# Index projections on unnormalised rows, a stationary small projection and reordered key copies in a hybrid decoder step on one core

## What was changed

1. **Index chunks on X.** The gain g1 is multiplied into the weights: VectorE scales each block of WIX in place (`s_wixg`), and TensorE multiplies it with the unnormalised X. The factor of each row is a factor of each column of the result, and VectorE multiplies it on when it copies a chunk out of PSUM (`index_out`), in place of ScalarE's copy. The first two chunks are made together, block by block. Between blocks 5 and 6, and 6 and 7, three matmuls with the ones take the row sums of SUMSQ, in which VectorE has added up the eight squares; they replace the 24 matmuls of L482. WIX is loaded in four parts, alternating with the four of X. XN is still made, after the exits of the first two chunks.
2. **Small projection.** Blocks of WSM (16 columns) are stationary and XN moves. Block k writes PSUM partitions 32 (k % 4) onward, so four partial sums stand side by side; ScalarE copies them out, and ten matmuls with a 0/1 selector add them and turn them the way they were.
3. **Waits and order.** The load of CM also waits until TensorE has read X for the last time. The first keys are transposed and copied before the head weights are formed; the wait for CM moves to the first combination. In the rounds VectorE copies the first keys of round j + 1 before the scores of round j.

```diff
                 for q in range(4):
                     sp.dma_start(X[:, 2 * q:2 * q + 2, :], a["X"][:, 2 * q:2 * q + 2, :]).then_inc(s_x[q], 16)
-                sp.dma_start(WIX, a["WIX"]).then_inc(s_wix, 16)
-                sp.dma_start(WSM, a["WSM"]).then_inc(s_wix, 16)
+                    sp.dma_start(WIX[:, 2 * q:2 * q + 2, :], a["WIX"][:, 2 * q:2 * q + 2, :]).then_inc(s_wix[q], 16)
+                sp.dma_start(WSM, a["WSM"]).then_inc(s_wsm, 16)
                 sp.dma_start(WB[0], a["WG"][0]).then_inc(s_load[0], 16)
                 sp.wait_ge(s_xn, KD)
+                sp.wait_ge(s_full[0], 2)
+                sp.wait_ge(s_full[1], 3)
                 sp.dma_start(CM, a["COMB"]).then_inc(s_cmd, 16)
...
+                def row_sums(c0, t0, n):
+                    return pe.matmul(BK[6 + c0 // 512][:, c0 % 512:c0 % 512 + n], C("ONES"), SUMSQ[:, t0:t0 + n], start=True, stop=True)
                 for k in range(KD):
-                    pe.wait_ge(s_sq, k + 1)
-                    for t0, n in TOKENS:
-                        last = pe.matmul(PP[0][:, t0:t0 + n], C("ONES"), STG[k % 2][:, t0:t0 + n], start=(k == 0), stop=(k == KD - 1))
-                    last.then_inc(s_sqmm if k < KD - 1 else s_full[0], 1)
-                uses[0] = 1
-                pe.wait_ge(s_wix, 32)
+                    pe.wait_ge(s_x[k // 2], 16)
+                    pe.wait_ge(s_wixg, k + 1)
+                    for c in range(2):
+                        for t0, n, c0 in THIRDS:
+                            last = pe.matmul(PP[(c + 1) % 2][:, c0:c0 + n], WIX[:, k, c * P:(c + 1) * P], X[:, k, t0:t0 + n],
+                                             start=(k == 0), stop=(k == KD - 1))
+                        if k == KD - 1:
+                            last.then_inc(s_full[(c + 1) % 2], 1)
+                    if k == KD - 3:
+                        pe.wait_ge(s_sqa1, KD - 1)
+                        row_sums(0, 0, 512)
+                        row_sums(512, 512, 512).then_inc(s_sqmm, 1)
+                    if k == KD - 2:
+                        pe.wait_ge(s_ln1, 1)
+                        row_sums(0, SEQ, NS).then_inc(s_sqmm, 1)
+                uses[:] = [1, 1]
+                for c in range(2, 5):
+                    project((c + 1) % 2, KD, lambda k: WIX[:, k, c * P:(c + 1) * P], lambda k: X[:, k, :])
+
+                pe.wait_ge(s_wsm, 16)
                 pe.wait_ge(s_xn, KD)
-                for c in range(5):
-                    project((c + 1) % 2, KD, lambda k: WIX[:, k, c * P:(c + 1) * P], lambda k: XN[:, k, :])
+                pe.wait_ge(s_free[0], uses[0])
+                for t0, n, c0 in THIRDS:
+                    for k in range(KD):
+                        r = 32 * (k % 4)
+                        last = pe.matmul(PP[0][r:r + 16, c0:c0 + n], WSM[:, k, :], XN[:, k, t0:t0 + n], start=(k < 4), stop=(k >= 4))
+                last.then_inc(s_full[0], 1)
+                uses[0] += 1
+                pe.wait_ge(s_free[0], uses[0])
+                pe.wait_ge(s_sel, 1)
+                pe.wait_ge(s_std, 1)
                 for t in range(NT + 2):
                     t0, n = (t * P, P) if t < NT else (SEQ, NS) if t == NT else (T - P, P)
-                    for k in range(KD):
-                        last = pe.matmul(BK[6][0:n, t * 16:(t + 1) * 16], XN[:, k, t0:t0 + n], WSM[:, k, :],
-                                         start=(k == 0), stop=(k == KD - 1))
+                    last = pe.matmul(BK[6][0:n, t * 16:(t + 1) * 16], PARTS[:, t0:t0 + n], SEL, start=True, stop=True)
                 last.then_inc(s_sm, 1)
-                pe.wait_ge(s_wl, 1)
-                pe.matmul(BK[7][:, 0:DEC_B], WLT[0:NS, :], C("BEQ", NS, DEC_B), start=True, stop=True).then_inc(s_wcolp, 1)
-                pe.wait_ge(s_qb, 1)
-                pe.wait_ge(s_cm, 1)
-                for b in range(2):
-                    pe.wait_ge(s_free[b], uses[b])
...
+                pe.wait_ge(s_free[1], uses[1])
                 transpose_keys(0, 0)
+                pe.wait_ge(s_wl, 1)
+                pe.matmul(BK[7][:, 0:DEC_B], WLT[0:NS, :], C("BEQ", NS, DEC_B), start=True, stop=True).then_inc(s_wcolp, 1)
+                pe.wait_ge(s_qb, 1)
                 with pe.Fori(0, 7) as j:
                     scores(j, False)
...
-                act.activation(STG[3], STG[2], ACT.Exp, scale=-0.5).then_inc(s_free[0], 1)
-                for c in range(5):
-                    b = (c + 1) % 2
-                    act.wait_ge(s_full[b], (c + 1) // 2 + 1)
-                    thirds_out(act, QI[:, c, :] if c < 4 else KI, b, ACT.Copy).then_inc(s_free[b], 1)
+                act.activation(STG[0][:, 0:SEQ], psum[:, 3072:4096], ACT.Ln, scale=1.0 / DM, bias=eps).then_inc(s_ln1, 1)
+                act.wait_ge(s_sqmm, 2)
+                act.activation(STG[0][:, SEQ:T], BK[6][:, 0:NS], ACT.Ln, scale=1.0 / DM, bias=eps).then_inc(s_ln1, 1)
+                act.wait_ge(s_ln1, 2)
+                act.activation(RN1, STG[0], ACT.Exp, scale=-0.5).then_inc(s_std, 1)
+                act.wait_ge(s_full[0], 3)
+                thirds_out(act, PARTS, 0, ACT.Copy).then_inc(s_free[0], 1)
...
                 for k in range(KD):
-                    dve.scalar_tensor_tensor(out=XN[:, k, :], in0=X[:, k, :], scalar=V("g1", k), in1=STG[3],
+                    dve.wait_ge(s_wix[k // 2], 16)
+                    dve.tensor_scalar(WIX[:, k, :], WIX[:, k, :], V("g1", k), None, ALU.mult).then_inc(s_wixg, 1)
+                    if k:
+                        dve.wait_ge(s_sq, k + 1)
+                        if k > 1:
+                            dve.wait_ge(s_sqa1, k - 1)
+                        dve.tensor_tensor(SUMSQ, STG[0] if k == 1 else SUMSQ, STG[k % 2], ALU.add).then_inc(s_sqa1, 1)
...
+                def index_out(c):
+                    b = (c + 1) % 2
+                    out = QI[:, c, :] if c < 4 else KI
+                    two = slice(0, 2 * THIRD)
+                    dve.wait_ge(s_full[b], c // 2 + 1)
+                    dve.tensor_tensor(out[:, two].rearrange("p (g n) -> p g n", n=THIRD),
+                                      PP[b][:, 0:1024].rearrange("p (g n) -> p g n", n=512)[:, :, 0:THIRD],
+                                      RN1[:, two].rearrange("p (g n) -> p g n", n=THIRD), ALU.mult)
+                    dve.tensor_tensor(out[:, 2 * THIRD:T], PP[b][:, 1024:1024 + T - 2 * THIRD], RN1[:, 2 * THIRD:T], ALU.mult).then_inc(s_free[b], 1)
+                for c in range(2):
+                    index_out(c)
+                for k in range(KD):
+                    dve.scalar_tensor_tensor(out=XN[:, k, :], in0=X[:, k, :], scalar=V("g1", k), in1=RN1,
                                              op0=ALU.mult, op1=ALU.mult).then_inc(s_xn, 1)
...
+                for c in range(2, 5):
+                    index_out(c)
...
-                with dve.Fori(0, 8) as j:
-                    for g in range(4):
-                        for hh in range(2):
...
+                with dve.Fori(0, 7) as j:
+                    for g in range(1, 4):
+                        keys_out(j, g)
+                    keys_out(j + 1, 0)
+                    scores_out(j)
+                for g in range(1, 4):
+                    keys_out(7, g)
+                scores_out(7)
```

More of the change, by code:

```diff
@@ L271, in program @@
         COAS = at(coas, A_CH * 27).rearrange("p (c t) -> p c t", t=27)
+        SEL = at(take(16), 16)
+        SUMSQ, RN1, PARTS = STG[2], STG[3], STG[1]
         assert top[0] <= ARENA, top[0]
         own_a, own_v, own_g, s_const = lasting("own_act"), lasting("own_dve"), lasting("own_pool"), lasting("consts_in")
-        s_wix, s_x = sem("idx_weights_in"), sems("x_in", 4)
-        s_sq, s_sqmm, s_std, s_xn = sem("squares"), sem("squares_summed"), sem("deviation"), sem("normed")
+        s_wix, s_x, s_wsm, s_wixg = sems("idx_weights_in", 4), sems("x_in", 4), sem("small_weights_in"), sem("idx_weights_scaled")
+        s_sq, s_sqa1, s_sqmm, s_ln1 = sem("squares"), sem("squares_added"), sem("squares_summed"), sem("squares_log")
+        s_std, s_xn, s_sel = sem("deviation"), sem("normed"), sem("selector")
         s_full, s_free = sems("pp_full", 2), sems("pp_free", 2)
@@ L313, in out_by @@
             return min(N_OUT, step - step // 12 if step <= 26 else 24 + 2 * (step - 26))
-        U0 = 3
+        U0 = (3, 3)
         class Own:
@@ L529, in scores @@
                             if g == bb == 0:
+                                pe.wait_ge(s_cm, 1)
                                 pe.wait_ge(s_sce, j)
@@ L639, in _ @@
                     if k >= 2:
[L640 removed]
+                        act.wait_ge(s_sqa1, max(1, k - 2))
                     act.activation(STG[k % 2], X[:, k, :], ACT.Square).then_inc(s_sq, 1)
[L642 removed]
+                act.wait_ge(s_sqmm, 1)
                 act.wait_ge(s_const, 32)
[L644 to L650 removed]
+                act.activation(STG[0][:, 0:SEQ], psum[:, 3072:4096], ACT.Ln, scale=1.0 / DM, bias=eps).then_inc(s_ln1, 1)
```

(25 more changed lines are left out.)

10 lines of the change are left out of this document (2 added, 8 removed).

## What the kernel has to compute

```python
def rms_norm(x, g):
    y = x * rsqrt(mean(x * x, axis=-1) + EPS)
    return y * g

xn = rms_norm(x, norm1_g)
(qkv_a, beta_raw, a_raw, z_a, qkv_b, q_idx, k_idx, w_idx, gate_a, gate_b) = split_cols(xn @ w_in)
# q_idx: 8 heads of 64, k_idx: 64, w_idx: 8 (with beta_raw and a_raw: 16 small columns)

dots = einsum('bthd,bsd->bths', q_idx, k_idx_keys) * (D_IDX ** -0.5)
score = einsum('bths,bth->bts', relu(dots), w_idx)
_, idx = top_k(score, 256)
```

## Where the time went without the edit

| | |
|---|---|
| median of 3 runs | 2981.34 us (2981.24 to 2982.09) |
| the profiled execution | 2983.22 us, span 2981.5 us |
| PE busy | 2500.8 us (84% of the span), 15070 records |
| DVE busy | 1717.7 us (58%) |
| ACT busy | 956.6 us (32%) |
| POOL busy | 609.4 us (20%) |
| mean granted clock of TensorE | 0.896 of full |

### One profiled run, no edit

The page is one execution under the profiler, slowest core; times in us unless marked ns, Lnnn a source line. Parts: engine busy times, 40 slices in busy tenths (PEclk is TensorE's granted clock), DMA queues, the critical chain, the costliest instruction groups (busy, mean ns, idle before and its releaser), DMA issues. The chain is left out here.

```text
span 2981.5 us, 39739 instructions
## 1 busy us (share of the span) xinstructions
PE 2500.8 (84%) x15070; PEld 2009.9 (67%) x15070; DVE 1717.7 (58%) x2962; ACT 956.6 (32%) x1507; POOL 609.4 (20%) x618
## 2 busy tenths in 40 slices
PE   6989999999678980788784488899699999969997
PEld 3744466665245550688772356899599999969996
DVE  1032799999998786545545346543554445534444
ACT  2022644444431551222204234121322223214443
POOL 0011000000002775232233476211000000002221
PEclk9889999999889995799855689899799999989998
DMA  4033011111113987200003765330211111133111
GB/s 179 4 120 106 1 59 66 66 66 58 68 56 135 320 328 243 96 0 0 4 1 127 238 183 143 140 154 1 70 65 65 65 65 65 65 124 147 39 39 60
DMA packets 75306, 285.10 MB, mean 96 GB/s; under 512 B 11376, under 2 KB 18032, under 8 KB 68944
## 3 DMA queue, kind: packets, MB, share of 16 engines
q1 hardware_dynamic: 44176, 168.80, 15.4%
q0 software_dynamic: 30752, 113.65, 11.7%
q10 hardware_dynamic: 288, 1.44, 0.1%
HBM read 228.48 MB, written 55.44 MB: 95 GB/s over the span
## 5 line engine op out<-in xcount | busy, mean ns | idle before, releaser
L2304 PE MATMUL psum<-up_parts 128*128 128x272 f32 x4224 | 530.1, 288 | 27.9 <-DVE up_parts L2359 27.9
L2304 PEld LDWEIGHTS psum<-up_parts 128*128 128x128 f32 x4224 | 529.9, 188 | 28.7 <-issue 28.7
L473 PE MATMUL psum<-base,rest 128*128 128x364 f32 (+1 forms) x1392 | 429.8, 470 | 18.0 <-DVE base L770 14.0
L473 PEld LDWEIGHTS psum<-base,rest 128*128 128x128 f32 x1392 | 265.2, 191 | 182.4 <-issue 22.1
L2476 PE MATMUL psum<-down_parts 128*128 128x272 f32 x2112 | 272.7, 291 | 33.5 <-DVE down_parts L2529 26.7
L2476 PEld LDWEIGHTS psum<-down_parts 128*128 128x128 f32 x2112 | 269.4, 189 | 36.8 <-DVE down_parts L2529 27.2
L600 PE MATMUL psum<-base,rest 128*128 128x364 f32 (+1 forms) x768 | 241.1, 474 | 17.9 <-ACT rest L691 13.0
L709 ACT ACTIVATE rest<-rest 128x384 bf16<-128x384 f32 (+2 forms) x192 | 184.3, 963 | 162.2 <-DVE rest L881 159.8
L600 PEld LDWEIGHTS psum<-base,rest 128*128 128x128 f32 x768 | 147.5, 192 | 111.7 <-ACT rest L691 13.4
L2131 PE MATMUL psum<-merge_parts 128*128 128x272 f32 x1536 | 198.0, 292 | 19.9 <-POOL merge_parts L2124 13.9
L2131 PEld LDWEIGHTS psum<-merge_parts 128*128 128x128 f32 x1536 | 197.6, 192 | 20.3 <-POOL merge_parts L2124 14.1
(11 more groups left out here) (399 smaller groups left out, 3706.6 us busy)
## 6 DMA issues: line engine op xcount, KB each, us to landing
rest<-in_WG SPq DMA_DIRECT2D x11, 2048.0 KB, 8.9
up<-in_WUP SPq DMA_DIRECT2D x44, 512.0 KB, 4.5
tmp_PR<-rest SPq DMA_DIRECT2D x40, 544.0 KB, 2.7
rest<-tmp_QS POOLq DMA_DIRECT2D x16, 1024.0 KB, 7.1
tmp_H<-base POOLq DMA_DIRECT2D x22, 544.0 KB, 4.8
down<-in_WDN SPq DMA_DIRECT2D x8, 1408.0 KB, 5.9
merge<-tmp_PR SPq DMA_DIRECT2D x16, 544.0 KB, 4.7
rest<-tmp_PR SPq DMA_DIRECT2D x12, 512.0 KB, 5.6
```

The costliest lines, as they stand in the source:

```text
L473: last = pe.matmul(PP[b][:, c0:c0 + n], weights(k), rhs(k)[:, t0:t0 + n], start=(k == 0), stop=(k == K - 1))
L2304: last = pe.matmul(PB[m][:, c0:c0 + TG], WUP[wp][b][:, k, m * P:(m + 1) * P], XP[xp][:, k, t0:t0 + TG], start=(k == 0 and n == 0), stop=(k ...
```

## On the chip

The kernel now needs 2.5% less time.

The changed kernel takes 2904.47 us (median of 4 runs, 2903.64 to 2906.97), before 2981.29 us. The ratio is 0.9746 with a 95% interval of 0.9729 to 0.9762: 2.5% less. The profiled execution took 2906.97 us, span 2905.3. Forecast were 2905.0 for the median and 2906.9 for the profiled execution.

The account below looks back on a forecast made before the run. TensorE, busy nearly throughout the opening but with different limits per stretch, was taken to bound the kernel. Gains of 28.5 + 24.3 + 16.7 + 6.8 = 76.3 us gave a median of 2905.0 us, range 2900 to 2917.

Parts of the forecast that it names:

- Part 1: Opening: index projections ahead of the norm end at 91.4 instead of 119.9 us; gain 28.5 us, bounds 26 to 30.
- The covers named: Opening: loads, VectorE's scalings and additions, logarithm and exponential hide beside the first two chunks' matmuls, leaving a 0.6 us gap.
- Part 2: Small projection through first scores: 12.1 us instead of 36.4; gain 24.3 us, ends 12.5 and 26.1.
- the four-fold overlap: Small projection: four matmuls run at once in different output partitions, 3.9 us instead of 14.6; earlier rows showed 3.35 times.
- the selector: After the small projection: ten matmuls adding the partial sums, 20 records, take 3.7 us; ends 1.8 (full clock) and 4.3.
- The late part of the chain: Before the first scores: keys out at 103.0, then VectorE's 0.9 us and the head weights' matmul; first scores taken as 103.5.
- Part 3: Rounds of sampled scores: keys copied before scores remove seven turns, 16.7 us, and four clock dips, 6.8 us.
- a microsecond taken from the opening is a microsecond of the whole: Whole kernel: the part behind about 320 us is untouched and waits only on what precedes it, so savings carry through fully.
- the column groups don't overlap: Rival, small projection: records start 0.30 us apart, costing 10.7 us more, 2915.7 us in all; chance 8%.
- the key copy isn't what holds the turn: Rival, rounds: another wait ends as late, so 16.7 + 6.8 us stay, 2928.5 us in all; chance 3%.
- the clock dips stay: Rival, rounds: dips in four of seven rounds have another cause and remain, 2911.8 us in all; chance 15%.
- The slower case: Rival: granted clock stays at 1.2 GHz, projections take 146.8 instead of 73.4 us, rounds up to 138 us more; chance 1%.

Follow-up runs that it names:

- Experiment 6: Changed kernel with the old opening (row sums by TensorE, norm of all rows, then projections, exits by ScalarE): 2935.14 us.
- experiment 1: Kernel before with only the rounds' new order (next round's first keys copied ahead of the scores): 2959.51 us, ratio to before 0.9927.
- experiment 10: Kernel before once more, no edit, for its profile: one run at 2984.22 us.
- experiment 4: Changed kernel with all blocks of the small projection summed into output partitions 0 to 15 instead of four groups in turn: 2919.15 us.
- experiment 3: Changed kernel with the rounds' old order, and two unused 512-column matmuls run by TensorE at each turn: 2920.1 us.
- experiment 8: Changed kernel once more, no edit: 2907.97 us, ratio to before 0.9755.
- experiment 5: Changed kernel with the old small projection (80 matmuls, XN stationary, 16 columns moving, no partial sums or selector): 2923.22 us.
- experiments 7 and 9: Changed kernel with small projection after the third chunk and first keys transposed before the last, key chunk, measured twice: 2902.61 us and 2901.67 us.

## Looking back

### Why the prediction held, point by point

**Part 1** was sized 28.5 us and measures 120.01 - 90.33 = 29.7. TensorE started at 12.32, not 13.5, since the constants were in at 11.5 in this execution and the first scaling took 0.56. That is luck in part: in the other profiles with the new opening the start lies between 12.41 and 12.96, and the first 36 matmuls take 23.66 to 25.20 us, against 24.17 here. Experiment 6 gives 30.3. The covers named did cover: loads, additions, logarithm and exponential stood beside the matmuls; the gap at the third chunk was 0.50 against 0.6; and one exit took 1.36 against 1.45.

**Part 2** was sized 24.3 and measures (156.32 - 120.01) - 11.2 = 25.1. Up to 1 us of that can be chance: the same old stage took 155.64 - 120.48 = 35.2 us in experiment 1 and 157.03 - 120.99 = 36.0 in experiment 10, instead of 36.3. Of its terms, the four-fold overlap was right (3.85 for 3.9, and experiment 4 shows its cause), the selector was sized too high (3.7 against 2.50, which is 0.125 us a record even at full clock, above the lower end of 1.8). The prediction called the 3.35 of the earlier trace rows nearer to the full factor of four than to 3.2; as a bare number it is not, and it is experiment 4's 3.84 that settles it. At the selector the clock was still full and fell only with the transposes, as these stretches of the changed kernel show:

```profile
95.40:97.90 2.50, 2.46 (x21) 1.00 0.00 0
97.90:101.50 3.60, 1.87 (x11) 0.55 0.73 237
```

The late part of the chain was right: keys, then 0.97 us of VectorE, then L556.

**Part 3** was sized 23.5 and measures (319.54 - 156.32) - (240.77 - 101.54) = 24.0; the 0.5 more is the first round (19.93 before, 19.41 after), whose slow start was shorter. The change isn't shown to be the reason: experiment 1 has the old opening and a first round of 175.07 - 155.64 = 19.43. Experiments 1 and 3 split it as the sum did: 16.7 for the turns, the rest for the clock.

**The sum** of the parts is 78.8 us, 2.5 more than the forecast 76.3. The profiled time came out within 0.1 us of the forecast all the same, because the part behind the last score copy took 2905.3 - 240.8 = 2664.5 us where it had taken 2981.5 - 319.5 = 2662.0. The step "a microsecond taken from the opening is a microsecond of the whole" holds to a few microseconds only. In the ten other profiles that part took between 2657.8 (experiment 1) and 2668.9 us (experiment 3), without a change in its work. Near the change the step holds well: 615 us behind the last score copy the same instruction of VectorE starts at 934.50 before and at 856.15 after, 0.4 us further from that copy. The up projection alone, 530.1 us before and 533.5 after, is more than the whole difference. In the second pair of profiles (experiments 10 and 8) the part is 2.2 us longer as well, so that the change itself costs some of it is not excluded. So the closeness of the total is partly luck; the stage times are the better test.

**The rivals.** That the column groups don't overlap and that the key copy isn't what holds the turn are refuted by the rows of after and by experiments 4 and 1. That the clock dips stay is refuted by the changed kernel itself (17.24 us a round at clock 1.00) and, for its reason, by experiment 3. The rule drawn on there, from the Trainium skill ("TensorE: Matmul & The Clock Gate", section "Why this matters for your kernels"), warned only of longer pauses; the measurement decides that the pauses of 2.1 us here cost clock as well, in three or four rounds of seven. The slower case, a clock that stays at its lower level, didn't come near: the granted clock is 1.00 through the three chunks from 46.25 to 90.30 and from the first score copy to the last. In the opening only the first matmuls, and the stretch from the transposes into the first scores, ran slow.

### What to carry to other kernels

When a row factor commutes with a projection, put it on where the result leaves PSUM: the norm then lies beside the matmuls instead of ahead of them. A projection to few columns should be stationary, with the long side moving, and its blocks spread over the four groups of output partitions. In a loop, let the engine that feeds TensorE first serve the next round and then tidy up the last: a pause of 2.1 us here cost 2.38 us and, through the clock, another 1.7 in about every second round.

### What the runs showed that was not expected

- Of two kinds of records that leave TensorE no gap, one kept the granted clock and one did not. 48 records with 16 stationary columns and up to 364 moving ones, one after the other for 14.8 us, ran at 1.00 (experiment 4), as 144 with 128 stationary columns did for 44.15 us (L478). In 160 records with 128 stationary and 16 moving columns it fell to 0.50 and stayed there (experiment 5). What decides was not measured.
- The clock column reads 1.00 for the very first stretch (12.3 to 46.25) although the first records are slow: 36 matmuls of L492 took 24.17 us, at the later rate of 0.61 each 22.0. The durations are to be trusted there, not the column.
- A gapless stream of 4224 equal records took 531.0 us in one execution of a program and 533.4 in another (experiments 7 and 9). A forecast to the microsecond has to leave that out.
